# A kept expert's weights loaded in two halves, and another's held behind the first gather

**Profiler page.** How to read it: one execution, slowest core, us unless ns; L and a number is a source line. 1 busy time by engine, 2 the same in 40 slices (tenths; PEclk the granted TensorE clock), 3 DMA queues, 4 the chain that set the end, 5 groups by cost and what they waited for, 6 DMA issues and landing times.

```text
span 1148.2 us, 14823 instructions
## 1 busy us (share of the span) xinstructions
PE 976.9 (85%) x5700; PEld 655.9 (57%) x5700; DVE 459.5 (40%) x855; ACT 318.4 (28%) x570; POOL 238.1 (21%) x333
## 2 busy tenths in 40 slices
PE   7999982897979778897999988893698979878888
PEld 6886872544545334486868567783454544444376
DVE  3458645021111111874369967646121111111583
ACT  3423211221212222423361454320122212222521
POOL 1011112242323211154000000012242322221135
PEclk9999995899989999898999999996699999999999
DMA  9543029899999998536322300009899999999601
GB/s 347 184 133 129 38 108 400 323 384 394 385 384 392 386 406 318 220 114 209 110 74 74 110 1 1 19 37 377 311 387 387 384 386 392 386 388 407 258 37 55
DMA packets 62715, 282.39 MB, mean 246 GB/s; under 512 B 16064, under 2 KB 19264, under 8 KB 46272
## 3 DMA queue, kind: packets, MB, share of 16 engines
q1 hardware_dynamic: 44912, 254.85, 57.6%
q0 software_dynamic: 11424, 21.00, 5.7%
q10 hardware_dynamic: 6320, 5.71, 1.5%
HBM read 275.23 MB, written 23.07 MB: 260 GB/s over the span
## 4 chain that ended last, share of the span: by engine, by line
PE 57%; DMA 29%; DVE 8%; issue 2%; ACT 2%; POOL 1%; SPq 0%; POOLq 0%; DVEq 0%; ACTq 0%
DMA wa<-in_e_w_in 26%; PE ps L1187 10%; PE ps L1075 9%; PE ps L1077 9%; PE ps L1076 9%; PE ps L1201 5%; PE ps L1054 2%; PE ps L1179 2%; PE ps L1028 2%; DMA B<-x_rows,idx_tok 1%; PE ps L1061 1%; PE ps L1172 1%; PE ps L970 1%; POOL scale L583 1%; PE ps L1007 1%
## 5 line engine op out<-in xcount | busy, mean ns | idle before, releaser
L1187 PE MATMUL ps<-wa,XT 128*64 128x256 f32 x1920 | 243.5, 411 | 67.4 <-DMA wa<-in_e_w_in 65.0
L1187 PEld LDWEIGHTS ps<-wa,XT 128*64 128x64 f32 x1920 | 147.5, 148 | 183.2 <-DMA wa<-in_e_w_in 74.7
L1586 DVE TENSOR_TENSOR XT<-XT,ps 128x128 f32<-128x128 f32 x64 | 18.4, 287 | 378.0 <-ACT XT L864 378.0
L1201 PE MATMUL ps<-wb,XT 128*64 128x512 f32 x480 | 115.8, 604 | 0.0
L583 POOL TENSOR_TENSOR scale<-scale,minus_half 128x1 f32<-128x1 f32 x20 | 30.5, 1524 | 371.1 <-DVE scale L1519 371.1
L860 ACT ACTIVATE XT<-ps 128x256 f32<-128x256 f32 x64 | 24.6, 384 | 280.1 <-PE ps L1187 280.1
L1077 PE MATMUL ps<-wb_r,XT_r 128*128 128x512 f32 x256 | 101.4, 396 | 0.0
L1589 DVE COPY B<-ps 64x512 f32<-64x512 f32 x64 | 44.4, 694 | 77.0 <-PE ps L1201 77.0
L1511 DVE TENSOR_TENSOR wa_r<-wa,wb_r 128x1024 fp32r<-128x1024 f32 x56 | 66.3, 1219 | 18.1 <-ACT wb_r L760 17.9
L626 POOL DMA_INDIRECT y_rows<-B,sts x60 | 56.2, 937 | 49.4 <-POOL sts L657 48.4
L870 ACT ACTIVATE B<-ps 64x512 f32<-64x512 f32 x64 | 37.7, 589 | 95.5 <-PE ps L1201 95.5
(11 more groups left out here) (229 smaller groups left out, 1589.2 us busy)
## 6 DMA issues: line engine op xcount, KB each, us to landing
wa<-in_e_w_in SPq DMA_DIRECT2D x60, 2048.0 KB, 27.2
wb<-in_e_w_out SPq DMA_DIRECT2D x60, 1024.0 KB, 22.0
wa<-in_ple_gw SPq DMA_DIRECT2D x4, 2048.0 KB, 17.9
wa<-y_rows SPq DMA_DIRECT2D x8, 1024.0 KB, 12.9
wa<-in_a_w_in SPq DMA_DIRECT2D x3, 2048.0 KB, 19.2
wa<-in_b_w_in SPq DMA_DIRECT2D x3, 2048.0 KB, 7.9
wa<-in_a_w_out SPq DMA_DIRECT2D x2, 2048.0 KB, 8.4
x_rows<-C ACTq DMA_DIRECT2D x8, 512.0 KB, 2.8
```

What stands on the lines that cost most here:

```text
L1187: last = mm(ps[n * BLK:(n + 1) * BLK, 2 + k, 0:FF], XGT[k][:, c, :], tile[:, c, n * FF:(n + 1) * FF], start=(c == 0), stop=(c == KD - 1))
L1201: last = mm(ps[n * BLK:(n + 1) * BLK, 4 + 2 * k + n, :], HT[k][:, c, :], tile[:, c, n * BANK:(n + 1) * BANK], start=(c == 0), stop=(c == 1))
```

**Old kernel.**

| what | value |
|---|---|
| median of 3 runs | 1148.39 us (1146.82 to 1152.11) |
| the profiled execution's own time | 1149.91 us |
| its span | 1148.2 us |
| TensorE busy | 976.9 us, 85% |
| VectorE busy | 459.5 us, 40% |
| granted TensorE clock, mean | 0.935 |
| chain that ended last: TensorE, DMA, VectorE | 57%, 29%, 8% |
| of it, loads of experts' input matrices | 26% |
| input matrix of a streamed expert, issue to landing, median | 27.2 us |
| HBM traffic over the span | 260 GB/s |

**Task.**

```python
def hier_moe(x, wg, bg, we, be, w_in, w_out):
    ...
    gate = (jax.nn.one_hot(g_sel, N_EGROUPS)[:, :, None] * in_group[:, None, :]).astype(x.dtype)
    ...
    for g in range(N_EGROUPS):
        h = jnp.einsum('td,edf->tef', xt, w_in_g[g])
        a, b = jnp.split(h, 2, axis=-1)
        h = jax.nn.silu(a) * b * gate[:, g, :, None]
        out = out + jnp.einsum('tef,efd->td', h, w_out_g[g])
    return out.reshape(bsz, seq, dm)
```

**Change tried.** The load of `O2A` is split by columns of its second dimension. The first half is issued early: in the first layer once the first mixer's last input block has been read, in the second once the last attention product is done. The second half is issued where the whole was. `OWB` and what follows it wait for the first gather (`xg_full[0]`); the wait for the fourth is gone. The semaphore `aside2_full` now counts three transfers in each layer.

```diff
@@ -490,6 +490,14 @@
                     load_expert(l, e)
 
+
+                if l == 0:
+                    sp.wait_ge(job_v, jobs["in", 3, NT - 1].nth)
+                else:
+                    sp.wait_ge(job_done, jobs["pv", len(UNITS) - 1].n + 1)
+                kept = e_w_in[l, ASIDES[0]].rearrange(ROWS_IN, p=P)
+                sp.dma_start(O2A[:, 0:KD // 2], kept[:, 0:KD // 2]).then_inc(aside2_full, 16)
+
                 sp.wait_ge(job_done, jobs["out", l, NT - 1, NB - 1].n + 1)
                 for e in range(RING):
                     if e >= 2:
@@ -498,9 +506,9 @@
 
                 sp.wait_ge(job_done, jobs["rt", l, NT - 1].n + 1)
                 sp.dma_start(OWA, e_w_in[l, ASIDES[1]].rearrange(ROWS_IN, p=P)).then_inc(aside_full, 16)
+                sp.wait_ge(xg_full[0], 16 * (l * NE // RING + 1))
                 sp.dma_start(OWB, e_w_out[l, ASIDES[1]].rearrange(ROWS_IN, p=P)).then_inc(aside_full, 16)
-                sp.wait_ge(xg_full[RING - 1], 16 * (l * NE // RING + 1))
-                sp.dma_start(O2A, e_w_in[l, ASIDES[0]].rearrange(ROWS_IN, p=P)).then_inc(aside2_full, 16)
+                sp.dma_start(O2A[:, KD // 2:], kept[:, KD // 2:]).then_inc(aside2_full, 16)
                 sp.dma_start(O2B, e_w_out[l, ASIDES[0]].rearrange(ROWS_IN, p=P)).then_inc(aside2_full, 16)
                 with sp.Fori(1, ASIDES[0] // RING) as it:
                     load_experts(l, it)
@@ -1236,7 +1244,7 @@
                         if aside is not None:
-                            pe.wait_ge((aside2_full, aside_full)[aside], 32 * (l + 1))
+                            pe.wait_ge(*((aside2_full, 48 * (l + 1)), (aside_full, 32 * (l + 1)))[aside])
                         else:
                             pe.wait_ge(wa_full[na % RING], full_a)
```

**Forecast.** The prediction took the kernel, where the change acts, to be bound by its weight stream. The sooner gather and a tenth or two for the restart made 3.0 us a layer, 6.1 us in all: 1142.3 us, range 1138.5 to 1147.0.

**Effect.** New time over old: 0.9936, so faster.

The changed kernel takes 1140.96 us (median of 7 runs, 1139.20 to 1145.12). The kernel before took 1148.39 us (7 runs). The ratio is 0.9936, 95% interval 0.9912 to 0.9959: 7.4 us by the medians. The profiled execution took 1140.18 us, its span is 1138.4 us, against 1148.2 us before; the two spans are 9.8 us apart, so only the medians are used for what the change is worth. The code grew by 8 lines ahead of the expert stage, so L1187 of before is L1195 after, L1179 is L1187, and L621 is L629.

What follows compares the result with a forecast made beforehand.

Steps and rivals of the forecast that it cites:

- The two gains are one and must not be added.: Expert stage: 2.7 us a layer from moving half the kept matrix and 2.9 us from a sooner first gather count once.
- The first gather in about 5 us, 2.9 us sooner.: Start of each layer's expert stage: without the output matrix beside it, the first gather lands in about 5 us, 2.9 us sooner.
- TensorE needs the weights to come sooner, and nothing else shortens the stage.: Expert stage, from about 231 us in the first layer: TensorE waits for input matrices with queues full, share 1.01 at 394 GB/s.
- The restart after the first gather and not the fourth is worth a tenth or two a layer.: Weight queue in the expert stage: waiting for the first gather gives up to 0.8 us more, counted as a tenth or two.
- The early half costs nothing where it lands.: Ahead of the expert stage: the 1,024 KB moved lands at no cost where queues are mostly empty, share 0.41 between 104 and 120 us.
- The way to the other side: First gather still takes 8 us by its own latency, queues empty 2.7 us a layer, later gathers collide: about 1150 us.

**Why the prediction held, and which of its steps failed.**

**The main cause.** The change took 7.4 us off (1148.39 to 1140.96 us), because the expert stage starts sooner: the output matrix that was held no longer fills the queues while the first gather runs, the gather takes 3.3 and 4.2 us in the two layers and not 7.9 and 8.0, and TensorE starts 4.6 and 3.8 us sooner after the gather is issued. TensorE frees the ring buffers that the next loads need, so its start moves the loads behind it. With TensorE's start alone held back by 15.2 us in the two layers and nothing moved in the weight queue, the kernel took 14.3 us longer than the changed one. With the hold alone undone it took 1147.74 us: the gathers were back at 7.8 and 7.5 us, and 1.2 us of gain were left, in an interval that includes none. The other part of the change, the half matrix loaded ahead of the stage, is needed for the full gain: with the hold and no early half the kernel took 1145.14 us, 3.8 us less than before.

**"The two gains are one and must not be added."** Half of this held. The two sizes, 8.4 us of sooner start and an estimated 5.4 us for 2.1 MB at 394 GB/s, would have made 13.8 us, and 7.4 came. But they are not one gain. The prediction's reason was that the held matrix takes the place of the removed half behind the gather; by that the hold alone, with nothing removed, should have given nothing, and it gave 3.8 us (1145.14 us, ratio 0.9941 to 0.9983 of the kernel before). The early half alone gave 1.9 us (1147.04 us, an interval that includes none): its queues ran thin later, at share 0.94 and 0.85 where they had been at 0.99 and 1.01, waiting for TensorE to free buffers. The parts measured apart make 5.6 us and the whole 7.4 us. That difference lies within the scatter of the runs, so it is not shown that they are worth more together.

**The first gather in about 5 us, 2.9 us sooner.** Right in kind; the size was the term most clearly off. It rested on the shortest gather of the kernel before, 4.8 us, as if that one had run alone. The gathers took 3.3 and 4.2 us, so the term was 4.6 and 3.8 us of sooner start, not 2.9. The two starts together moved by 8.4 us, of which 7.4 us reached the end; the prediction's 6.1 us were 1.3 short. That the predicted time, 1142.3 us, came this close to 1140.96 us is partly luck: the gather's term was too small by 2.6 us in the two layers, and not all of the sooner start reached the end.

The Trainium skill, "DMA: Bandwidth & Descriptors", section "Issuing engines are not separate DMA queues", says that transfers begun by different engines end up on the same 16 DMA engines and interleave there. The traces agree: GpSimd's gather went from 7.9 to 3.3 us when a matrix issued by SyncE was taken from beside it.

**"TensorE needs the weights to come sooner, and nothing else shortens the stage."** This step was wrong. It took the late part of the stage (share 1.01 at 394 GB/s, a wait at every few blocks) for the whole, and let the sooner restart of the weight loads carry the gain. Just after the restart the loads are paced by TensorE: input matrices go out one block, 6.3 us, apart. Weight loads that restart 3.8 us later in the first layer and 2.5 us later in the second, with TensorE's start left early, cost 1.1 us by the medians, inside the scatter. TensorE's start alone, later by 15.2 us in the two layers with nothing moved in the weight queue, cost 14.3 us; the queues then carried 254 and 235 GB/s in the 30 us after the first gather's issue, where the changed kernel had 341 and 333. The weights do have to come sooner, but it is mostly TensorE's start that decides when they do. The number did not suffer, because the restart and TensorE's start both wait for the same first gather.

The step also rested on a misread line. The 231 us from which TensorE was said to wait again and again is the time at which a load was issued. In the kernel before TensorE's first wait of over 0.4 us for an input matrix ended at 258.81 us, after 2.69 us.

The Trainium skill, "Perfetto Trace Analysis", section "Optimization Strategy", says that the most contended engine of a kernel can change over time. The trace of the changed kernel agrees: TensorE is busy for 10.00 of the 10 us from 214.45 us and, where it waits for weights, for 111.60 of the 134 us from 313 us.

**The restart after the first gather and not the fourth is worth a tenth or two a layer.** The cost is not settled, and the distance was misjudged. The prediction had put the two restarts at most 0.8 us apart. With the restart put back to the fourth gather it came 3.8 us later in the first layer and 2.5 us in the second, and the kernel took 1142.09 us, 1.1 us more than the changed one and inside the scatter of both. The hole it left in the queues (91 GB/s for 291 over 4 us) was real. It was partly made up, as the queues moved more afterwards (409 and 384 GB/s where the changed kernel had 385 and 377). Why the same busy share carried more bytes is not settled.

**The early half costs nothing where it lands.** It held: in the first layer it raised the share between 104 and 120 us from 0.41 to 0.51, and the first gather's issue stayed where it was (194.9 before, 194.5 after). In the second layer the stretch from GpSimd's last mask of the attention to the first gather's issue took 207.6 us with the early half (592.64 to 800.22) and 207.7 us with the hold and no early half (595.55 to 803.22).

**The way to the other side**, a gather that still takes 8 us because that is its own latency, was wrong in its condition: 3.3 and 4.2 us for 7.9 and 8.0 showed that about half of the time had been other traffic.

**What to carry to other kernels.**

Where a short transfer starts a stage whose weights are streamed through few buffers, keep bulk loads out of its way: here a megabyte held for 20 us, with the queue restarted after the first gather, gave 3.8 us, and a megabyte a layer taken out of the stage 1.9 us, which is not clear of the scatter. A stage that ends up waiting for its weights can still be paced by the consumer at its beginning, so look at the issue times of the loads and not only at the busy share. And a load moved out of the stage pays in full only if something is ready to take its place in the queue: 2.1 MB were worth an estimated 5.4 us by rate and gave 1.9 us alone. So count the bytes that the queues carry in the stage's first stretch, and test the parts alone and together.

**What the runs showed of the hardware.**

An indirect gather of 64 rows of 4 KB landed in about 3 to 4 us when the bulk loads ahead of it were running out (share 0.55 to 0.62 in its first 4 us), and in 7.4 to 8.0 us with a megabyte more of them ahead of or beside it; a gather issued 3.9 us after the first met the restarted weights and took 7.6 us. At a busy share of 0.99 to 1.04 the 16 DMA engines moved anything from 363 to 409 GB/s over 8 to 10 us, so equal shares did not mean equal bytes.
